# Expert 0's bias products side by side over 32 rows, and two dense products in the router's waits

### Which function is being tuned?

```python
logits = jnp.dot(xf, w_router) + b_router            # 256 tokens, 32 experts
top_v, top_e = lax.top_k(logits, 4)
gates = jax.nn.softmax(top_v, axis=-1)
...
def expert_block(args):                              # for each expert e
    tok, e = args
    xb = x_ext[tok]
    gu = jnp.dot(xb, w_gate_up[e]) + b_gate_up[e]    # 1024 -> 2048, the bias in question
    gate = jnp.minimum(gu[:, :D_FF], SWIGLU_LIMIT)
    up = jnp.clip(gu[:, D_FF:], -SWIGLU_LIMIT, SWIGLU_LIMIT)
    act = gate * jax.nn.sigmoid(SWIGLU_ALPHA * gate) * (up + 1.0)
    return jnp.dot(act, w_down[e]) + b_down[e]
```

### What does the change do?

The four bias products of expert 0 are issued one after the other ahead of `logit_part(1, 1)`. Each bias product, of every expert, contracts over 32 rows in place of one; `brow` is set to zero once by GpSimd, and the first load into it waits for that. A product of 256 columns is issued where the second pair of expert 0 stood, and the one in the wait for the second mask has 512 columns in place of 256.

```diff
@@ sync
             load_d(0, 1, 5)
+            sp.wait_ge(consts, 8)
             load_brow(0, tint(0))
@@ gpsimd
+            pool.memset(brow[:, :, :], 0.0).then_inc(consts, 1)
@@ tensor
-            def tint_first(h):
-
-                if h == 0:
-                    pe.wait_ge(ld_brow[tint(0)], 16)
-                for c in range(2):
-                    i = 2 * h + c
-                    mm = pe.matmul(bank[h][c * CAP:(c + 1) * CAP, :], ones[32 * i:32 * i + 1, 0:CAP],
-                                   brow[32 * i:32 * i + 1, tint(0), :], start=True, stop=False, skip_group_check=True)
-                if h:
-                    mm.then_inc(brow_used, 1)
+            def tint_first():
+
+                pe.wait_ge(ld_brow[tint(0)], 16)
+                for i in range(4):
+                    h, c = i // 2, i % 2
+                    mm = pe.matmul(bank[h][c * CAP:(c + 1) * CAP, :], ones[32 * i:32 * i + 32, 0:CAP],
+                                   brow[32 * i:32 * i + 32, tint(0), :], start=True, stop=False, skip_group_check=True)
+                mm.then_inc(brow_used, 1)
+
+            def dense(n):
+
+                pe.matmul(bank[ACC[3]][:, 0:n], ones[:, :], xres[:, 0, 0:n], start=True, stop=True)
@@
             fold_parts(0)
-            tint_first(0)
+            tint_first()
             logit_part(1, 1)
-            tint_first(1)
+            dense(SEQ)
             fold_parts(1)
             pe.wait_ge(mask_ready, 1)
...
-            pe.matmul(bank[ACC[3]][:, 0:SEQ], ones[:, :], xres[:, 0, 0:SEQ], start=True, stop=True)
+            dense(BANK)
             pe.wait_ge(mask_ready, 2)
@@ in tinted, for experts 1 to 31
-                    mm = pe.matmul(bank[h][c * CAP:(c + 1) * CAP, :], ones[32 * i:32 * i + 1, 0:CAP],
-                                   brow[32 * i:32 * i + 1, u, :], start=True, stop=False, skip_group_check=True)
+                    mm = pe.matmul(bank[h][c * CAP:(c + 1) * CAP, :], ones[32 * i:32 * i + 32, 0:CAP],
+                                   brow[32 * i:32 * i + 32, u, :], start=True, stop=False, skip_group_check=True)
```

### Where does the old version spend its time?

The page is one execution under the profiler, slowest core; times in us unless marked ns, Lnnn a source line. Parts: engine busy times, 40 slices in busy tenths (PEclk is TensorE's granted clock), DMA queues, the critical chain, the costliest instruction groups (busy, mean ns, idle before and its releaser), DMA issues.

```text
span 1061.7 us, 11938 instructions
## 1 busy us (share of the span) xinstructions
PE 1037.9 (98%) x4769; PEld 385.3 (36%) x4769; DVE 193.6 (18%) x472; ACT 140.9 (13%) x294; POOL 5.5 (1%) x23
## 2 busy tenths in 40 slices
PE   8999999999999999999999999999999999999997
PEld 4655543333333333333333333333333333233332
DVE  2162232111111111111111111111111111101111
ACT  2144420111111100110011111111111011001101
POOL 1000000000000000000000000000000000000000
PEclk9999989999999999999999999999999999999999
DMA  9954698999999999999999999999999999999995
GB/s 339 366 213 159 272 370 351 429 427 428 429 426 429 429 427 429 429 428 429 426 428 429 426 430 427 427 429 429 427 429 427 429 428 427 430 428 427 427 426 233
DMA packets 40796, 424.63 MB, mean 400 GB/s; under 512 B 6433, under 2 KB 7497, under 8 KB 15689
## 3 DMA queue, kind: packets, MB, share of 16 engines
q1 hardware_dynamic: 40760, 424.37, 95.4%
q10 hardware_dynamic: 16, 0.00, 0.0%
HBM read 423.31 MB, written 1.05 MB: 400 GB/s over the span
## 4 chain that ended last, share of the span: by engine, by line
PE 72%; DMA 14%; SPq 12%; issue 1%; DVE 0%; ACT 0%; DVEq 0%
PE bank L1549 29%; PE bank L1585 15%; DMA ring<-in_w_gate_up 9%; SPq L397 8%; PE bank L1172 6%; DMA ring<-in_w_down 5%; PE bank L1511 4%; PE bank L1477 4%; SPq L409 3%; PE bank L1366 3%; PE bank L1456 2%; PE bank L1488 2%; SPq L401 1%; PE bank L1569 1%; PE bank L1208 1%; DMA ring<-in_w_in 1%
## 5 line engine op out<-in xcount | busy, mean ns | idle before, releaser
L1549 PE MATMUL bank<-ring,xe_t 128*64 128x512 f32 x2048 | 450.3, 595 | 12.9 <-DMA ring<-in_w_gate_up 12.3
L1549 PEld LDWEIGHTS bank<-ring,xe_t 128*64 128x64 f32 x2048 | 142.7, 137 | 317.1 <-issue 288.3
L1585 PE MATMUL bank<-ring,late 128*64 128x512 f32 x992 | 219.9, 595 | 0.6 <-DMA ring<-in_w_down 0.6
L1094 DVE TENSOR_SCALAR gate_c<-bank 128x512 f32<-128x512 f32 x32 | 22.1, 691 | 646.8 <-PE bank L1549 646.8
L1585 PEld LDWEIGHTS bank<-ring,late 128*64 128x64 f32 x992 | 68.8, 137 | 127.6 <-issue 123.9
L778 ACT ACTIVATE s_sb<-bank 128x256 f32<-128x256 f32 x32 | 12.3, 384 | 466.5 <-PE bank L1560 466.5
L1172 PE MATMUL bank<-ring 128*128 128x512 f32 x160 | 72.0, 596 | 0.7 <-issue 0.5
L1511 PE MATMUL bank<-late,s_sb 64*128 64x512 f32 x256 | 63.6, 615 | 0.9 <-ACT late L794 0.9
L1477 PE MATMUL bank<-xres,pick 128*64 128x512 f32 x248 | 60.1, 605 | 0.0
L794 ACT ACTIVATE late<-bank 128x512 f32<-128x512 f32 x32 | 19.1, 597 | 229.3 <-PE bank L1585 229.3
L1172 PEld LDWEIGHTS bank<-ring 128*128 128x128 f32 x160 | 29.1, 190 | 32.0 <-issue 31.5
(11 more groups left out here) (205 smaller groups left out, 401.2 us busy)
## 6 DMA issues: line engine op xcount, KB each, us to landing
ring<-in_w_gate_up SPq DMA_DIRECT2D x127, 2048.0 KB, 35.9
ring<-in_w_down SPq DMA_DIRECT2D x62, 2048.0 KB, 34.4
ring<-in_w_in SPq DMA_DIRECT2D x5, 2048.0 KB, 14.8
ring<-in_w_out SPq DMA_DIRECT2D x2, 2048.0 KB, 10.6
ring<-in_w_down SPq DMA_DIRECT2D x4, 1024.0 KB, 26.2
ring<-in_w_gate_up SPq DMA_DIRECT2D x2, 1024.0 KB, 5.9
ring<-in_attn_bias SPq DMA_DIRECT2D x1, 1536.0 KB, 18.0
xres<-in_x SPq DMA_DIRECT2D x2, 512.0 KB, 4.8
```

The lines of the kernel that those rows point to most:

```text
L1549: mm = pe.matmul(bank[h][c * CAP:(c + 1) * CAP, :], xe_t[:, k, :], w[:, k % RUN, at:at + BANK], start=False, stop=(k == KD - 1), skip_grou ...
L1585: mm = pe.matmul(dst[c * CAP:(c + 1) * CAP, :], turned[:, at:at + CAP], w[:, k % DRUN, c * BANK:(c + 1) * BANK], start=(k == 0), stop=(k = ...
```

### How fast was the old version?

| | us |
|---|---|
| time, median of 3 runs | 1064.18 (1063.72 to 1065.49) |
| profiled execution | 1063.47 |
| its span | 1061.7 |
| PE busy | 1037.9 (98%) |
| VectorE busy | 193.6 (18%) |
| ScalarE busy | 140.9 (13%) |
| granted PE clock, mean over the span | 0.996 |
| DMA | 424.63 MB, 400 GB/s |

### What did the forecast say?

Transfers bound the kernel over the long run, with one hole of about 3 us to close. Fold 0.5, gather 1.7, transposes 0.4 and rank product 0.2 sum to 2.8 us: likeliest 1061.5 us, range 1060.7 to 1064.4.

### Did it help?

The edit hardly moved the run time (-0.27%).

| | before | after |
|---|---|---|
| median of 9 runs each, us | 1064.18 (1063.32 to 1065.53) | 1061.45 (1060.79 to 1061.97) |
| span of the profiled execution, us | 1061.7 | 1059.4 |
| granted PE clock, mean over the span | 0.996 | 0.999 |

The ratio is 0.9973, with a 95% interval from 0.9965 to 0.9981: faster by 2.7 us. The spread of the runs is narrower too, 1.2 us against 2.2.

A forecast was written before the change was run, and what follows sets the result against it.

The forecast's parts named there:

- That what is won there reaches the end: Transfers idle from 161 to 162 us, awaiting expert 0's first gate-up products; up to about 3 us gained carries through.
- The earlier fold: Before the router's second fold: without the second bias pair, it starts at 150.8 us instead of 151.3, winning 0.5 us.
- The gather: Expert 0's gather, 3.68 us at granted clock 0.50 against 1.94 for a later one: full clock wins 1.7 us.
- The smaller terms: At full clock, about 0.4 us off the four transposes beside their copies and 0.2 off the last rank product.
- The last rank product: Ahead of expert 0's gather: the kept-up clock takes 0.2 us off it.
- The transposes with the copies around them: Expert 0's four transposes, 1.30 us before: the kept-up clock takes about 0.4 us off them beside their copies.
- Whether the clock holds to the end of the gather: Uncertain: a fall a few us later, on expert 0's first products, leaves about 1.2 us; as now, 0.5 or nothing.
- The way to a slower time: Clock falls wholly on expert 0's gate-up products, 3.4 us instead of 2.3; 512-column product eats 0.5: 1065.1 us; slower 0.04.
- The zeroing: Setting the bias buffer to zero and the wait for it lie far ahead of need.
- the bias products of experts 1 to 31: In the other experts, these last as long with 32 rows as with one.

### Why was the prediction right?

**The main cause.** The kernel is 2.7 us faster (1064.18 to 1061.45) mainly because TensorE keeps its full clock of 2.4 GHz through the end of the router and the gather of expert 0, where it was granted 1.2 GHz before. Between the router's first fold and the first gate-up product of expert 0, the changed kernel needs 8.10 us in place of 10.60. With the 32 rows alone, in the old order, it needs 8.63: 1.97 us are the clock's and 0.53 the new order's. What keeps the clock is how many rows of the array the products ahead of the gather use, not how long PE is busy: with expert 0's bias products and both dense products contracting over one row, and PE busy throughout, all 11 executions had a mean clock of 0.997 or 0.998 (1063.35 us); with the same dense products over 128 rows all 11 had 0.999 or 1.000 (1061.25 us). In times of whole kernels, the rows alone gave 1061.85 us against 1063.77 for the kernel before in the same comparison, 1.9 us.

**That what is won there reaches the end** was forecast from a hole in the transfers just behind, and a DMA share of 1.01 from 640 us on. It held. The load that waits for expert 0's first products was issued at 161.31 us before and at 158.84 after, 2.47 us earlier, and the hole closed except for part of a microsecond; the end moved by 2.7 us, with the interval of the ratio allowing 2.0 to 3.7. That this lies so near to the forecast 2.8 is in part luck: the chain in front of that load became only 2.50 us shorter, the profiled spans differ by 2.3 us (1061.7 and 1059.4), and 33 other executions of the kernel before had a median of 1063.77 us in place of 1064.18.

**The earlier fold**, forecast at 0.5 us because the second pair of bias products held PE past ScalarE's copy: the second fold started 2.60 us after the first before and 2.14 after, and the second rank product stood 4.60 us behind the first fold and now 4.09, 0.51 us less. The side-by-side order is what does it: without the new 256-column product the fold was as early. Order alone, with one row and without new dense products, took 1062.84 us against 1064.02, but its clock also fell for a shorter time in the profiled execution (gather 2.84 us against 3.68), so that 1.2 us gained is not the order's alone.

**The gather**, forecast to win 1.7 us: 3.68 us before and 1.95 after, 1.73.

**The smaller terms were too large.** The last rank product was to bring 0.2 us. Its own time fell from 0.64 to 0.41 us, but the gather waits for VectorE's work on the ranks, and from rank product to gather it was 0.57 us and is 0.51: 0.06 us. The transposes with the copies around them were to bring 0.4 us and brought 0.20 (5.43 - 3.50 from the start of the gather to the gate-up product, less the 1.73): at full clock PE waits for ScalarE's and VectorE's copies of the gathered rows, which do not get shorter (0.38 us before and 0.39 after on ScalarE, 0.42 both times on VectorE). The sum on the chain is 0.51 + 1.73 + 0.06 + 0.20 = 2.50 us where 2.8 was forecast.

**Whether the clock holds to the end of the gather** was the step left uncertain, and it did: a mean granted clock of 0.999 or 1.000 in all nine executions. The forecast credited the 32 rows and the dense products together; the runs show that the 32 rows alone are enough in most executions, and that the clock held in all of them wherever a dense product over the whole array was added to the one that the kernel before has. ("Dense" names the products whose output nobody reads; "side by side" is the new order, all four bias products together.)

| ahead of the gather | us | executions of 11 with a mean clock of 0.998 or less |
|---|---|---|
| 32 rows, side by side, 256-column product twice | 1061.53 | 0 |
| one row, side by side, 256 and 512 columns dense | 1061.25 | 0 |
| 32 rows, side by side, no new dense product | 1061.41 | 3 |
| 32 rows, old order | 1061.85 | 1 |
| one row, side by side, no new dense product | 1062.84 | 10 |
| one row, side by side, both dense products with one row | 1063.35 | 11 |

The kernel before had 0.998 or less in all 33 executions beside the first four of these (median 1063.77 us) and in all 21 beside the last two (1064.02 us), and was slowest where the clock was lowest: in the 21, 1065.1 to 1065.6 us at 0.995, and 1063.0 to 1063.9 at 0.998.

**The way to a slower time** was a clock that falls as long as before, but wholly on expert 0's gate-up products, with a 512-column product at half clock that delays the second mask's rank product. The clock did not fall, so it was not met. Its forecast time of 1065.1 us is 0.2 below its own terms: 1064.2, plus 3.4 for the slow gate-up products, less the 2.3 that the low clock no longer costs ahead of them, is 1065.3. Where the clock was made to fall, with bias and dense products of one row, the 512-column product took 2.07 us and the rank product stood 5.59 us behind the first fold in place of 4.60. The chain was 11.12 us long in the profiled execution, 0.5 more than in the kernel before. So the delay by the 512-column product is real; but the clock was back at 1.00 from 159 us on, before the gate-up products at 160.04, and the median of that kernel, 1063.35 us, is not above the 1064.02 of the kernel before in the same comparison. A slower kernel was thus not seen.

**The zeroing** took 0.94 us of GpSimd at 14.2 us, a hundred ahead of the load that waits for it at 116.5, and each instruction of the bias products of experts 1 to 31 took 613 ns with 32 rows and with one, as forecast. The loop's 32 rows therefore give and cost nothing that these traces show; a kernel with 32 rows for expert 0 only was not run.

### What carries over to other kernels?

Look at the granted clock in short windows around every stretch of small products, even where PE shows as fully busy: a fall is felt in the products behind it, and it costs the whole kernel only what the next shared limit (here a hole in the weight stream) passes on. Products of one row take as long as those of 32 rows and do not keep the clock. Contract over 32 zero-filled rows, which held it in 10 of 11 executions here in the old order and in 8 of 11 side by side, and add a whole-array product in a wait that is there anyway, which made the 8 into 11. One whole-array product of 256 columns beside bias products of one row was not enough, as the kernel before has it; 256 and 512 columns together were. Count a higher clock only on the engine that has it: the copies between its steps take their old time and soon are what the chain waits for.

### What did the runs show of the hardware?

The clock follows how many rows of the array the products use. With PE busy for all of 145 to 154 us, the clock fell from 1.00 to 0.50 inside 150 to 152 us when the bias and dense products contracted over one row, and stayed at 1.00 when the same dense products had 128 rows. The rows count even where they hold zeros: of the 32 rows that each bias product reads, 31 were only zeroed, and with them as the one change the clock held in 10 of 11 executions. The Trainium skill says in "TensorE: Matmul & The Clock Gate", section "What's actually happening", that the gate follows how busy the PE has been recently. By busy time in the profile alone the clock should not have fallen here, so the measurement decides: in this kernel the rows in use have to be counted with the busy time. What the columns in use count for was not tested.

Which executions lose the clock varies while the work does not. With the 32 rows and no new dense product, three of 11 executions had a mean clock of 0.998 and took 1062.4 to 1063.4 us, and the other eight, at 0.999 or 1.000, took 1061.0 to 1061.7. A median near the best time thus does not show that the clock is safe; the mean clock of every execution does. How near the changed kernel itself stands to the edge was not tested beyond its nine runs.
